# Layer-norm outputs transposed by the DMA engines instead of TensorE and ScalarE

**Profiler page.** The page is one execution under the profiler, slowest core; times in us unless marked ns, Lnnn a source line. Parts: engine busy times, 40 slices in busy tenths (PEclk is TensorE's granted clock), DMA queues, the critical chain, the costliest instruction groups (busy, mean ns, idle before and its releaser), DMA issues.

```text
span 5263.0 us, 87266 instructions; the slowest of 8 cores (5246.6 to 5263.0 us)
## 1 busy us (share of the span) xinstructions
PE 4983.8 (95%) x26064; PEld 2310.7 (44%) x26064; DVE 3117.3 (59%) x4857; ACT 1744.9 (33%) x3481; POOL 640.1 (12%) x1009
## 2 busy tenths in 40 slices
PE   3798799999999999999999999999999999999978
PEld 1343344444444444444444444444444444444433
DVE  1365556566565656656566565666656566665654
ACT  0143324334242433414334242342424234242421
POOL 1023102010020201001020010100101010010100
PEclk8898899999999999999999999999999999999989
DMA  9957855554545555444554544545455554545442
GB/s 196 214 134 187 197 176 159 164 169 134 189 143 167 159 162 170 133 164 142 186 162 143 185 133 165 173 143 182 143 172 149 181 156 142 183 143 172 142 121 96
DMA packets 299371, 845.98 MB, mean 161 GB/s; under 512 B 34896, under 2 KB 55696, under 8 KB 298928
## 3 DMA queue, kind: packets, MB, share of 16 engines
q1 hardware_dynamic: 261648, 775.91, 45.4%
q0 software_dynamic: 37280, 64.50, 8.4%
HBM read 827.75 MB, written 77.09 MB: 172 GB/s over the span
## 4 chain that ended last, share of the span: by engine, by line
PE 85%; DVE 5%; DMA 5%; issue 3%; POOL 1%; ACT 1%; DVEq 0%; SPq 0%; POOLq 0%; ACTq 0%
PE ps_all L645 22%; PE ps_all L670 22%; PE ps_all L650 21%; PE ps_all L694 6%; PE ps_all L796 4%; PE ps_all L775 4%; DMA ringB<-w_big 3%; PE ps_all L744 1%; PE ps_all L682 1%; PE ps_all L804 1%; DVE h L1056 1%; PE ps_all L756 1%; DMA actS<-xt 1%; DVE h L1054 1%; DMA big_bf<-ringB 1%
## 5 line engine op out<-in xcount | busy, mean ns | idle before, releaser
L670 PE MATMUL ps_all<-ringB,hid 128*128 128x512 bf16 x5632 | 1267.4, 384 | 46.9 <-DMA ringB<-w_big 46.9
L670 PEld LDWEIGHTS ps_all<-ringB,hid 128*128 128x128 bf16 x5632 | 546.2, 99 | 714.5 <-issue 91.7
L1015 DVE SCALAR_TENSOR_TENSOR ft<-ft,ps_all 128x512 f32<-128x512 f32 x704 | 481.8, 684 | 585.1 <-ACT ft L828 583.3
L828 ACT ACTIVATE ft<-ps_all 128x512 f32<-128x512 f32 x704 | 421.2, 598 | 1143.6 <-PE ps_all L645 1136.0
L645 PE MATMUL ps_all<-xh,ringB 128*128 128x512 bf16 x2640 | 642.8, 388 | 92.2 <-DMA wbd<-lru_w 49.1
L650 PE MATMUL ps_all<-hf,ringB 128*128 128x512 bf16 x2992 | 709.9, 380 | 7.4 <-DVE ft L1015 7.1
L645 PE MATMUL ps_all<-hf,ringB 128*128 128x512 bf16 x2992 | 711.2, 381 | 2.9 <-ACT hf L841 2.9
L650 PE MATMUL ps_all<-xh,ringB 128*128 128x512 bf16 x2640 | 628.6, 381 | 4.0 <-DVE ft L1015 4.0
L991 DVE SCALAR_TENSOR_TENSOR h<-h,ps_all 128x512 f32<-128x512 f32 x384 | 263.5, 686 | 610.1 <-PE ps_all L670 539.4
L1018 DVE TENSOR_TENSOR hid<-ft,ps_all 128x512 bf16<-128x512 f32 x704 | 484.4, 688 | 185.0 <-PE ps_all L650 139.8
L650 PEld LDWEIGHTS ps_all<-hf,ringB 128*128 128x128 bf16 x2992 | 292.0, 98 | 367.9 <-issue 23.8
(11 more groups left out here) (158 smaller groups left out, 4545.7 us busy)
## 6 DMA issues: line engine op xcount, KB each, us to landing
ringB<-big_bf SPq DMA_DIRECT2D x960, 512.0 KB, 4.0
ringS<-small_bf SPq DMA_DIRECT2D x512, 256.0 KB, 4.2
ringB<-w_big POOLq DMA_DIRECT2D x64, 512.0 KB, 24.8
h<-x SPq DMA_DIRECT2D x64, 512.0 KB, 6.1
big_bf<-ringB SPq DMA_DIRECT2D x64, 512.0 KB, 12.5
y<-h SPq DMA_DIRECT2D x64, 512.0 KB, 5.6
xh<-xt POOLq DMA_DIRECT2D x15, 1024.0 KB, 11.9
ringB<-big_bf SPq DMA_DIRECT2D x60, 256.0 KB, 5.0
```

The lines of the kernel that those rows point to most:

```text
L670: op = pe.matmul(o, hd[:, f, s * 128:s * 128 + nt], big_slot(e)[:, (f % 4) * 512:(f % 4 + 1) * 512], start=f == 0, stop=f == NF - 1)
L828: act.activation(o, psum[i % NBANK_B][:, 0:width(t)], AF.Tanh, scale=0.5).then_inc(S["FUt"], 1)
L1015: dve.scalar_tensor_tensor(f, f, 1.0, go, ALU.add, ALU.mult).then_inc(S["evac"], 1)
```

**Starting point.**

- device time, median of 3: 5262.35 us (5257.07 to 5268.23)
- profiled execution: its time, its span: 5264.5 us, 5263.0 us
- PE (matmul) busy: 4983.8 us, 95%
- DVE, ACT, POOL busy: 59%, 33%, 12%
- granted TensorE clock, mean of each core: 0.976 to 0.978
- DMA, mean over the span: 161 GB/s
- DMA queues' packet time, share of 16 engines: 45.4% (hardware queue), 8.4% (software queue)

**Reference program.**

```python
h = layer_norm(ALPHA * x + 0.5 * swiglu(x, ffn1), ln1_g, ln1_b)        # DFF = 2816
z = h @ w_in                                   # -> q | k | v | x_lru | gate_lru
# sliding-window attention with sinks (8 q heads, 2 kv heads) on q, k, v
# causal conv (width 4) + gated linear recurrence, width 512, on x_lru, times gelu(gate_lru)
h = layer_norm(ALPHA * h + concat(attn, lru) @ w_out, ln2_g, ln2_b)
h = layer_norm(ALPHA * h + 0.5 * swiglu(h, ffn2), ln3_g, ln3_b)
y = h + sigmoid(h @ w_ple_gate) * (p @ w_ple)
```

**Patch.** For every prompt tile but the last, and for the sample, the steps T and TC are dropped. A step TD takes T's place in the order: ScalarE waits for its own cast LNc and issues a DMA that reads `lp` and writes `xh` or `hf` transposed. Each landing has a semaphore. The users (the first X of the projection, the first FU of the second feed-forward, each PL) wait for the landings, and a later cast into the same `lp` buffer waits for the landing of the transpose that reads it. The last tile keeps T and TC.

```diff
+    def by_dma(self, t):
+
+        return t != self.ntiles - 1
...
         p[u + 2].append(("LNc", t, ln, s))
-        q[u + 2].append(("T", t, ln, s))
-        p[u + 3].append(("TC", t, ln, s))
+        if self.by_dma(t):
+            q[u + 2].append(("TD", t, ln, s))
+        else:
+            q[u + 2].append(("T", t, ln, s))
+            p[u + 3].append(("TC", t, ln, s))
...
+        self.copies = [st for st in self.seq if st[0] == "LNc"]
...
+    def norm_landed(q, t, ln, s):
+
+        if not plan.by_dma(t):
+            q.wait_ge(S["TC"], N("TC", t, ln, s))
+        elif t == SMP:
+            q.wait_ge(d_tS[ln], 16)
+        else:
+            q.wait_ge(d_t[ln][s], 16 * (t + 1))
+
+    def all_landed(q, t, ln):
+        for s in range(1 if t == SMP else 4):
+            norm_landed(q, t, ln, s)
...
                     if w == 2:
-                        pe.wait_ge(S["TC"], N("TC", t, 1, 0 if t == SMP else 3))
+                        all_landed(pe, t, 1)
...
-                pe.wait_ge(S["TC"], N("TC", t, 0, 0 if t == SMP else 3))
+                if st == ("X", t, 0):
+                    all_landed(pe, t, 0)
...
-                pe.wait_ge(S["TC"], N("TC", t, 2, s))
+                norm_landed(pe, t, 2, s)
...
                 if n >= 2:
-                    act.wait_ge(S["T"], n - 1)
+                    _, t_, ln_, s_ = plan.copies[n - 2]
+                    if plan.by_dma(t_):
+                        norm_landed(act, t_, ln_, s_)
+                    else:
+                        act.wait_ge(S["T"], N("T", t_, ln_, s_))
                 act.copy(lp[n % 2][0:rows(t), :], h_rows(t, s)).then_inc(S["LNc"], 1)
+            elif k == "TD":
+                _, t, ln, s = st
+                nt = rows(t)
+                act.wait_ge(S["LNc"], N("LNc", t, ln, s))
+                act.dma_start(out=act_of(t, ln)[:, :, s * 128:s * 128 + nt],
+                              in_=lp[plan.ordinal[("LNc", t, ln, s)] % 2][0:nt, :], transpose=True
+                              ).then_inc(d_tS[ln] if t == SMP else d_t[ln][s], 16)
```

More of the change, by code:

```diff
@@ L523, in build @@
     d_h = [[dsem("h%d_%d" % (i, s)) for s in range(4)] for i in range(2)]
+    d_t = [[dsem("t%d_%d" % (i, s)) for s in range(4)] for i in range(3)]
+    d_tS = [dsem("tS%d" % i) for i in range(3)]
     d_hS, d_actS = dsem("hS"), dsem("actS")
```

**Predicted.** The prediction took TensorE, busy 95% of the span, to bound the kernel. A gross gain of 135 us less 45 us given back made some 90 us, about 5170 us, in a range of 5100 to 5360.

**Outcome.** New time over old: 1.0083, so slower.

The change made the kernel slower: 5301.77 and 5313.41 us, against 5257.07 to 5268.23 us in four executions of the kernel before (a ratio of 1.0083, 95% interval 1.0055 to 1.0111). The profiled execution took 5301.77 us, its slowest core 5300.1 us.

A forecast was written before the change was run, and what follows sets the result against it.

The forecast's parts named there:

- The removed work: On TensorE, 1464 of 1560 transposes go: about 115 us by busy time, 82 us by the timeline.
- gross gain of 135 us: TensorE's removed transposes plus its vanished waits before them: 120 to 155 us, taken as 135 in the net sum.
- I take 6 to 7 us: Landing time of a DMA transpose at the first norm; TensorE then waits 2 to 3 us at the projection, 15 times.
- DMA has room: The DMA queues can take the transposes, since only 50 MB join 846 MB.
- The hold of ScalarE: Late landings keep the cast buffers in use and hold ScalarE with its tanh behind the cast: 10 us added.
- The room of 6.3 us per buffer: With two cast buffers a landing may take about 6.3 us before in-order ScalarE is held.
- the condition that the prediction set for a slower kernel: Slower if a transpose takes 10 us or more to land or holds ScalarE's queue several microseconds at issue.
- 5400 us: Time if each of 183 transposes stalls the tanh, with 2 us of stall at each beyond the gross gain's worth.
- The projection's own wait: TensorE waits 2 to 3 us for the first norm's landings at the projection, 15 times, some 35 us.
- 40 us goes too: TensorE's 42.6 us before transposes, waiting for ScalarE's cast: 15/16 goes unless it returns at the next wait.

**Why the prediction was wrong.**

**The main cause.** The first norm's transposes run into a burst of weight loads, which starts when the down projection's last pass frees six slots of the weight ring at once. With the change the second of a tile's four landings there took 9.1 to 16.6 us in 14 of 15 tiles, and the median of all four is 6.8 us; with the loads spread out and nothing else altered the median is 2.8 us, and the kernel goes from 5302 or 5313 us to 5234 to 5237 us, while the same spreading without the change gives 5255 to 5264 us, as before. Late landings keep a cast buffer in use, ScalarE stands before its next cast (133.4 us over the span at this norm; in 80 us of it the landing alone was missing, in the rest VectorE's result too), the tanh behind that cast is late, and TensorE waits for PSUM banks: 65.6 us where it was 11.1.

**The removed work was sized right by the timeline.** The prediction had two figures for it, 82 us (183 groups of 0.45 us) and 115 us by busy time, and its gross gain of 135 us lies midway between sums that use the one and the other. At full clock the matmul group behind a group of transposes started 2.17 us after the group ahead of it (4577.64, 4579.81), and without the transposes 1.72 us after (4609.48, 4611.20): 0.45 us each. The 82 us hold; the busy figure counts 0.61 us for eight transposes, whose tail overlaps the next matmul.

**The step that failed: "I take 6 to 7 us" for a landing, and "DMA has room".** Both were read from figures over the whole span: the median landings of plain loads (4.2 and 6.9 us) and the 50 MB beside 846. The stretch in question says otherwise: in the kernel before, the DMA engines were 89% and 100% busy in the two 5 us windows at tile 14's first norm at 289 and 322 GB/s, while they had been idle just before. The median landing at the first norm, 6.8 us, is the figure that was forecast, but no more than by luck: it lies between landings of 2.8 us on free engines and of up to 16.6 us in the burst (once, in the second tile, 21.4 us), and it is the late ones that cost.

**The hold of ScalarE was named and priced at 10 us.** This is the term of the sum that was most undersized: TensorE's wait for the banks behind the held tanh rose by 54.5 us. The room of 6.3 us per buffer was about right (7.1 us in the run with the loads spread out, from the issue at 4546.59 to the next cast into that buffer at 4553.65), and so was the condition that the prediction set for a slower kernel, a landing of 10 us or more. It came about mostly at one transpose of four in the first norm, 16 times, and at the other norms 7 times for 35.1 us of ScalarE, not at each of 183, so the time rose by 0.8% and not to 5400 us. That figure was itself not what its terms give: 183 stalls of 2 us are 366 us, which less the gross 135 us is some 5490 us. The projection's own wait, priced at 35 us, was 8.2 us: the hold delays everything, so the last transpose is issued after the burst and lands in 3 to 6 us. With four cast buffers in place of two, which mostly free ScalarE, that wait became 100.3 us and the kernel took 5350 us.

**"40 us goes too" failed as well.** The 42.6 us that TensorE stood before transposes were not spread evenly over the tiles: 21.4 us stood in the last tile, which keeps its transposes, so half could not go. Another 12.5 us near the start came back as one wait of 20.6 us for landings. And the wait for the attention's weights (`Pn`) grew from 47.5 to 70.6 us; even with the loads spread out it was 74.7 us. The likely reason, argued and not tested, is that TensorE arrives earlier at a result of VectorE that is not earlier: the wait for `Pn` at 4724 us, for one, was 2.20 us, and at the same place of the kernel with the change, at 4766 us, it is 3.09 us, longer by as much as two removed groups of 0.45 us.

**The issue on ScalarE is not the cause.** It takes 1.23 us in place of a copy of 1.01 us; leaving it at all three norms but moving the loads gave a kernel faster than before, and so did leaving it at two norms of three (5236 to 5252 us).

**The clock took a part that the prediction left out.** The mean granted clock of the cores was 0.976 to 0.978 before and 0.971 to 0.973 after; with the loads spread out it was 0.974 to 0.976. About 0.005 of 5300 us is 27 us, an upper estimate of the work lost, as the clock was also low while TensorE stood idle. Two sums are measured: TensorE's busy time fell by 52.1 us and its idle time rose by 89.2 us, and the difference is the 37.1 us by which the profiled span grew. That the 52.1 us are 82 us of removed transposes less some 20 to 30 us of slower matmuls fits these figures, but is not shown by a run of its own.

**What to carry to other kernels.**

Price a DMA by the stretch in which it runs and not by its median: look in windows of a few microseconds for bursts, which a weight ring makes, as here, when a pass frees several slots at once. Ask the same of a wait that is to go: see in which tiles it stands before taking a share of it. When a wait stands in an in-order engine's program, what it costs is what stands behind it, here the tanh; more buffers only move the wait if the landing is late. Before moving work from the bounding engine to the DMA queues, spread the loads out: here that cost nothing and turned 0.8% slower into 0.6% faster.

**What the runs showed of the hardware.**

- A DMA transpose of 128x1024 bf16 from and to SBUF, on half-free DMA engines, landed in 2.8 us, faster than the median plain load of 256 KB from memory (4.2 us). The Trainium skill, "Advanced Engine Details and Errata", section "X-Bar Transpose (TRN2)", says that transpose DMAs are as fast as regular ones; here this holds outside the burst only.
- In a burst of loads the same transpose took 9 to 16 us. Its packets show two parts of that. First it hardly starts: the transposes' first packet of data starts 1.1 us after the issue on free engines, but for the second transpose of each first norm it was 3.8 to 4.5 us in 14 of 15 tiles, while, at tile 14 from 4610 to 4614 us, the loads' queue started 379 packets with 98.1% of the engines' time and the transposes' queue 2. Then both queues run together, and the engines moved 150 GB/s at a full share in place of 346. The transposes' packets of data are of 256 bytes, 1024 for each transpose; the loads' queue carried 775.91 MB in 261648 packets, 2.97 KB each. The Trainium skill, "DMA: Bandwidth & Descriptors", section "Queues, rings and completion order", says that each DMA engine takes turns between the queues for which it has work, a whole packet at a time, which is typically 9 to 17 descriptors. Turns do not show in the first part; whether the transposes' work had reached the engines by then no run here shows.
- The issue of a transpose on ScalarE's queue, 1.23 us as a rule, grew to as much as 5.9 us in the burst and once to 11.7 us, at the first tiles, where weights are also still being cast.
- A short idle gap of TensorE can cost more than itself. In the kernel with spread loads TensorE stood 3.09 us, and the next eight matmuls took 3.25 us in place of 1.89, with a mean granted clock of 0.61 over a stretch spent partly at full speed, 2.4 GHz, and partly at the half level of 1.2 GHz. It does not follow each time: in the kernel before, after a gap of 2.21 us at 4110.52 us the next eight took 3.25 us too, and after one of 2.20 us at 3497.94 us they took 1.90. TensorE's timeline and the stretch (PE clock in the third column from the right):

```profile
3481.87 0.72 PE L775 MATMUL ps_all<-ident_sb,Pn 128*128 128x128 bf16 x8 [3.09 <-DVE Pn L1147]
3482.53 3.25 PE L676 MATMUL ps_all<-xh,ringB 128*128 128x512 bf16 x8
```

```profile
3484.00:3487.00 3.00, 3.00 (x10) 1.07 (x9) 2.08 (x3) 1.61 (x2) 0.00 (x0) 0.61 0.92 97
```
